# Differential attention with queries on partitions, the two components' rows joined before one weighting

## The diff under test

Scores are now computed with 128 queries on partitions and up to 1024 keys along the columns. A row (32 per head, in the order of `tile_of`) is done in 1 to 4 steps; a step has two exponentials, one per component, each of which also sums its row. The bias of near blocks is added by TensorE, as a product with the identity in two bf16 parts. Two rows (a "half") share a buffer: when both are done, VectorE forms E1 + rho * E2 with rho = -lam * (sum of component 1) / (sum of component 2) per query, a DMA turns the joined rows (`dma_start_transpose`, SBUF to SBUF) so that keys lie on partitions, and TensorE weights them once with V. The rows' common denominator is left to the norm behind, whose EPS is scaled to match. q, k, v and gate of 128 tokens come from one product of 512 columns (a "unit"); norms are over columns, by VectorE and GpSimd, and q and k are turned by DMA. The units of the next head are placed between the steps of this one. The order of work on every engine is fixed by a function, `plan`, from assumed durations. The attention's output is stored as rows in DRAM and turned when the output projection loads it. The tails `tail1` to `tail3`, `row_scales`, `yn_transposes` and the head loops of before go.

```diff
+def stt_cuts(i):
+    nb = tile_of(i) + 1
+    k = -(-nb // 8)
+    return [(nb * q // k, nb * (q + 1) // k) for q in range(k)]
+def dma_cuts(i):
+    cuts = stt_cuts(i)
+    return [(cuts[q][0], cuts[min(q + 1, len(cuts) - 1)][1], min(q + 2, len(cuts))) for q in range(0, len(cuts), 2)]
+def half_rows(g):
+    i = 4 * (g % 16 // 2) + 2 * (g % 2)
+    return i, i + 1
...
+        if h + 1 < HEADS:
+            put("pool", t + 12, "bias", h + 1)
+            for i in range(32):
+                for a in (0, 1):
+                    push(t + 24 + 4.3 * i + 0.9 * a, 0.89, "unit", 32 * (h + 1) + i, a)
+        if h + 2 < HEADS:
+            put("pool", t + 162, "wq", h + 2)
+        for n, (i, s, b0, b1) in enumerate(HSTEPS):
+            p, r = divmod(i, 4)
+            g = 16 * h + 2 * p + r // 2
+            if s == 0 and r % 2 == 0:
+                put("pool", t - 8, "zero", g)
+            e = 0.38 + 0.107 * (b1 - b0)
+            last = b1 == tile_of(i) + 1
+            put("pe", t - 0.9, "scores", h, n)
+            put("act", t, "exp", h, n, 0)
+            put("act", t + e, "exp", h, n, 1)
+            fill(t - 0.3, 1.7 * (2 * e) / 2.47 - (0.4 if last else 0.0))
...
+            put("dve", t + 0.3, "ratio", g)
+            td = t + 1.0
+            for row, ii in enumerate(half_rows(g)):
+                cuts = stt_cuts(ii)
+                for q, (lo, hi) in enumerate(cuts):
+                    td += 0.07 + 0.133 * (hi - lo)
+                    put("dve", td, "mixp", g, row, lo, hi)
+                    if q % 2 or q == len(cuts) - 1:
+                        put("sp", td + 0.3, "turn", g, row, q // 2)
+            for row, ii in enumerate(half_rows(g)):
+                nb = tile_of(ii) + 1
+                for j in range(0, nb, 8):
+                    push(t + 11 + 0.001 * j + 0.1 * row, 0.07 * min(8, nb - j), "pv", g, row, j, min(nb, j + 8), row == 1 and j + 8 >= nb)
+    while pend:
+        t = fill(t, 99) + 0.1
+    return {e: [x[2] for x in sorted(todo[e])] for e in todo}
...
+    E1 = [sb("E1_%d" % i, [128, WROW], BF16) for i in range(3)]
+    E2 = [sb("E2_%d" % i, [128, WROW], BF16) for i in range(2)]
+    PT = [sb("PT%d" % i, [128, WROW], BF16) for i in range(2)]
...
+    sq = sb("sq", [128, 2, 256], BF16)
...
+        for what in PLAN["pe"]:
+            kind = what[0]
+            if kind == "unit":
+                k, part = what[1:]
+                h, i = divmod(k, 32)
+                tb = tile_of(i)
+                bank = k % 6 if k < 32 else 7
+                if part == 0:
+                    if i == 0:
+                        pe.wait_ge(d_wq, 64 * (h + 1))
+                    if k > 32:
+                        pe.wait_ge(s_evict, k)
+                    elif 6 <= k < 32:
+                        pe.wait_ge(s_evict, k - 5)
+                for kk in range(4 * part, 4 * part + 4):
+                    m = pe.matmul(ps[:, bank, :], xT[:, kk, tb * 128:(tb + 1) * 128], wq[:, :, kk, :], start=(kk == 0), stop=(kk == 7))
+                if part:
...
+        if N:
+            pe.wait_ge(s_exp, 2 * N - 1)
+        qs = (32 * h + (i ^ 1)) % 36
...
+        for comp in range(2):
+            for seg, lo, hi in near:
+                c0, at = (lo - (nb - 2)) * 128, (lo - b0 - 4 * seg) * 128
+                for part in range(2):
+                    pe.matmul(ps[:, 2 * slots[comp] + seg, at:at + (hi - lo) * 128], identb[:], bq[h % 2][:, part, c0:c0 + (hi - lo) * 128],
+                              start=(part == 0), stop=False, skip_group_check=True)
+        for seg in range(-(-(b1 - b0) // 4)):
+            lo, hi = b0 + 4 * seg, min(b1, b0 + 4 * seg + 4)
+            for comp in range(2):
+                d = slice(64 * comp, 64 * comp + 64)
+                m = pe.matmul(ps[:, 2 * slots[comp] + seg, 0:(hi - lo) * 128], Q[d, qs * 128:(qs + 1) * 128],
+                              K[h % 2][d, lo * 128:hi * 128], start=(hi <= nb - 2), stop=True, skip_group_check=True)
+        m.then_inc(s_scores, 1)
...
+        if j0 == 0:
+            if row == 0 and g:
+                pe.wait_ge(s_ocopy, g)
+            pe.wait_ge(d_turn[g % 3][row], landed(g, row))
+            if g % 16 == 0:
+                pe.wait_ge(s_values, 16 * (h + 1))
+        c0 = 128 * (1 - row)
+        for kb in range(j0, j1):
+            x0 = row_at(i) + kb * 128
+            m = pe.matmul(ps[:, 6, c0:c0 + 128], PT[g % 2][:, x0:x0 + 128], V[h % 2][:, slot_of(kb), :], start=(kb == 0), stop=(kb == nb - 1))
+        if end:
...
+            if kind == "exp":
+                h, n, comp = what[1:]
...
+                g = 16 * h + 2 * p + r // 2
+                if s == 0 and comp == 0 and r % 2 == 0:
+                    act.wait_ge(s_zero, g + 1)
+                    if g >= 3:
+                        for x in range(2):
+                            act.wait_ge(d_turn[g % 3][x], landed(g - 3, x))
+                    if g >= 2:
+                        act.wait_ge(s_mixp, STT_END[g - 1])
+                if comp == 0:
+                    act.wait_ge(s_scores, N + 1)
+                slot = (2 * N + comp) % 3
+                at = row_at(i)
+                w = (b1 - b0) * 128
+                act.activation(out=(E2[g % 2] if comp else E1[g % 3])[:, at + b0 * 128:at + b1 * 128],
+                               in_=ps[:, 2 * slot:2 * slot + 2, :].rearrange("p a b -> p (a b)")[:, 0:w], func=AF.Exp,
+                               accum_out=acc[:, g % 4, s, 2 - 2 * (r % 2) + comp:3 - 2 * (r % 2) + comp]).then_inc(s_exp, 1)
...
+        for what in PLAN["dve"]:
+            kind = what[0]
+            if kind == "evict":
+                k = what[1]
+                b = k // 2
+                v.wait_ge(s_unit, k + 1)
+                if b >= 2 and k % 2 == 0:
+                    v.wait_ge(s_norm, b - 1)
+                    v.wait_ge(s_square, b - 1)
+                    v.wait_ge(s_silu, b - 1)
+                v.tensor_copy(out=zs[b % 2][:, 1 - k % 2, :], in_=ps[:, k % 6 if k < 32 else 7, :]).then_inc(s_evict, 1)
...
+            elif kind == "ratio":
+                g = what[1]
+                v.wait_ge(s_exp, half_exps(g))
+                v.tensor_reduce(out=dsum[:, g % 4, :], in_=acc[:, g % 4].rearrange("p s c -> p c s"), axis=AX.X, op=ALU.add).then_inc(s_ratio, 1)
...
+            elif kind == "mixp":
+                g, row, lo, hi = what[1:]
+                at = row_at(half_rows(g)[row])
+                x = slice(at + lo * 128, at + hi * 128)
+                v.scalar_tensor_tensor(out=E1[g % 3][:, x], in0=E2[g % 2][:, x], scalar=rho[:, g % 4, 1 - row:2 - row], in1=E1[g % 3][:, x],
+                                       op0=ALU.mult, op1=ALU.add).then_inc(s_mixp, 1)
...
-            sp.dma_start(out=mix_d[8 + h, :, qc * 512:(qc + 1) * 512], in_=yat[n % 2][:]).then_inc(d_yat[n % 2], 16)
+        for what in PLAN["sp"]:
+            if what[0] == "turn":
+                g, row, q = what[1:]
...
+                lo, hi, there = dma_cuts(i)[q]
+                if row == 0 and q == 0 and g >= 2:
+                    sp.wait_ge(s_pv, g - 1)
+                sp.wait_ge(s_mixp, stt_before(g, row) + there)
+                x = slice(row_at(i) + lo * 128, row_at(i) + hi * 128)
+                sp.dma_start_transpose(out=PT[g % 2][:, x].rearrange("p (b q) -> p b q", q=128), in_=E1[g % 3][:, x]).then_inc(d_turn[g % 3][row], 16)
...
```

More of the change, by code:

```diff
@@ L52 @@
 UB = 10
[L53 to L76, removed]
@@ L79, with tile_of, row_steps @@
-NBIAS = sum(biased(*s) is not None for s in STEPS)
-BIAS_BEFORE = [2 * sum(biased(*s) is not None for s in STEPS[:i]) for i in range(NST + 1)]
+HEADS = 8
+WROW = 34 * 128
+def tile_of(i):
+    p, r = divmod(i, 4)
+    return (30 - 2 * p, 2 * p, 31 - 2 * p, 2 * p + 1)[r]
+def row_steps(i):
+    nb = tile_of(i) + 1
+    k = -(-nb // 8)
+    out, b = [], 0
+    for s in range(k):
+        n = (nb - b + k - s - 1) // (k - s)
+        out.append((b, b + n))
+        b += n
+    return out
+HSTEPS = [(i, s, b0, b1) for i in range(32) for s, (b0, b1) in enumerate(row_steps(i))]
@@ new lines, with row_at @@
+NSH = len(HSTEPS)
+ROW_END = {i: n + 1 for n, (i, s, b0, b1) in enumerate(HSTEPS)}
+def row_at(i):
+    p, r = divmod(i, 4)
+    return (32 - 2 * p) * 128 if r % 2 else 0
+def stt_cuts(i):
+    nb = tile_of(i) + 1
+    k = -(-nb // 8)
+    return [(nb * q // k, nb * (q + 1) // k) for q in range(k)]
[5 more added lines that the diff above has]
+    return i, i + 1
@@ new lines, with stt_before, landed, slot_of @@
+STT_END = [0]
+for g_ in range(16 * HEADS):
+    STT_END.append(STT_END[-1] + sum(len(stt_cuts(i)) for i in half_rows(g_)))
+def stt_before(g, row):
+    return STT_END[g] + (len(stt_cuts(half_rows(g)[0])) if row else 0)
+def landed(g, row):
+    return 16 * sum(len(dma_cuts(half_rows(x)[row])) for x in range(g % 3, g + 1, 3))
+def slot_of(t):
+    p = t // 2 if t < 16 else (31 - t) // 2
+    return 4 * p + 2 * (t % 2) + (t >= 16)
+def half_exps(g):
```

(242 more changed lines are left out.)

315 lines of the change are left out of this document (124 added, 191 removed).

## What the kernel has to compute

```python
q = rms_norm(zq, q_norm_gain[l])          # over the 64 channels of a component
k = rms_norm(zk, k_norm_gain[l])
lam = exp(sum(lambda_q1 * lambda_k1)) - exp(sum(lambda_q2 * lambda_k2)) + lam_init
...
s1 = jnp.einsum("bhqd,bhkd->bhqk", q1i, k1).astype(jnp.float32) * scale + bias
s2 = jnp.einsum("bhqd,bhkd->bhqk", q2i, k2).astype(jnp.float32) * scale + bias
p1 = jax.nn.softmax(jnp.where(mask, s1, NEG_INF), axis=-1)
p2 = jax.nn.softmax(jnp.where(mask, s2, NEG_INF), axis=-1)
p = (p1 - lam * p2).astype(vt.dtype)
return jnp.einsum("bhqk,bhkv->bhqv", p, vt)
...
att = rms_norm(att, subln_gain[l]) * (1.0 - lam_init)
y_att = att.reshape(bsz, s, ATT_WIDTH) * jax.nn.silu(g_att)
x = x + jnp.einsum("bse,ed->bsd", jnp.concatenate([y_lru, y_att], axis=-1), w_out[l])
```

## Where the time went without the edit

| | before |
|---|---|
| time, median of 3 runs | 2777.37 us (2771.78 to 2978.93) |
| span of the profiled execution, slowest core | 2773.0 us |
| spans of the 8 cores | 2747.1 to 2773.0 us |
| mean granted TensorE clock, by core | 0.910 to 0.919 |
| TensorE busy | 2182.6 us (79%) |
| ScalarE busy | 1723.5 us (62%) |
| VectorE busy | 1271.3 us (46%) |
| GpSimd busy | 40.1 us (1%) |
| chain that ended last, by engine | PE 55%, DVE 17%, issue 10%, ACT 9%, DMA 7% |

### Profiler output for the unedited kernel

The page is one execution under the profiler, slowest core; times in us unless marked ns, Lnnn a source line. Parts: engine busy times, 40 slices in busy tenths (PEclk is TensorE's granted clock), DMA queues, the critical chain, the costliest instruction groups (busy, mean ns, idle before and its releaser), DMA issues.

```text
span 2773.0 us, 47870 instructions; the slowest of 8 cores (2747.1 to 2773.0 us)
## 1 busy us (share of the span) xinstructions
PE 2182.6 (79%) x15890; PEld 1169.9 (42%) x15890; DVE 1271.3 (46%) x3175; ACT 1723.5 (62%) x2244; POOL 40.1 (1%) x50
## 2 busy tenths in 40 slices
PE   3477777729887889778878897887887888883999
PEld 2333333314454455345445444544544543551444
DVE  4567788753443453453354335435434434430111
ACT  3278788740687679579668346876966876880000
POOL 0000000000000000000000000000000000000000
PEclk9799999979899899889989998998998998996999
DMA  4511121030100100100020001001000000006665
GB/s 145 141 20 27 27 35 27 20 53 1 12 11 5 14 9 7 13 10 7 3 34 7 5 1 18 7 5 16 9 5 3 9 7 1 11 6 149 232 209 201
DMA packets 91639, 105.67 MB, mean 38 GB/s; under 512 B 44771, under 2 KB 72716, under 8 KB 91404
## 3 DMA queue, kind: packets, MB, share of 16 engines
q1 hardware_dynamic: 40748, 68.53, 7.7%
q0 software_dynamic: 46048, 17.30, 5.7%
q10 hardware_dynamic: 4608, 16.78, 1.5%
HBM read 86.34 MB, written 33.57 MB: 43 GB/s over the span
## 4 chain that ended last, share of the span: by engine, by line
PE 55%; DVE 17%; issue 10%; ACT 9%; DMA 7%; DVEq 1%; POOL 0%; ACTq 0%; SPq 0%; POOLq 0%
PE ps L348 16%; PE ps L247 13%; PE ps L327 11%; ACT pt L478 7%; PE ps L367 6%; PE ps L298 4%; DVE ps L640 3%; DVE accs L675 3%; DMA mixc<-mixscr 2%; PE ps L270 2%; PE ps L379 2%; DVE xc L571 2%; DMA wo<-w_out 1%; DVE uu L585 1%; DVE gl L593 1%
## 5 line engine op out<-in xcount | busy, mean ns | idle before, releaser
L478 ACT ACTIVATE pt<-ps 128x1024 bf16<-128x1024 f32 (+3 forms) x1152 | 1025.9, 964 | 231.3 <-DVE ps L640 133.6
L348 PE MATMUL ps<-Vc,pt 128*128 128x129 bf16 x8448 | 716.5, 229 | 77.0 <-DVE accs L675 73.7
L348 PEld LDWEIGHTS ps<-Vc,pt 128*128 128x128 bf16 x8448 | 514.0, 101 | 327.7 <-issue 316.3
L327 PE MATMUL ps<-qT,kT 64*128 64x512 bf16 (+3 forms) x1152 | 437.2, 381 | 141.7 <-ACT pt L478 140.1
L328 PE MATMUL ps<-qT,kT 64*128 64x512 bf16 (+3 forms) x1152 | 445.4, 388 | 0.0
L247 PE MATMUL ps<-xT,wh 128*128 128x512 bf16 x1536 | 366.3, 390 | 9.2 <-DVE yat L712 7.1
L640 DVE TENSOR_TENSOR ps<-ps,biasT 128x256 f32<-128x256 f32 (+1 forms) x624 | 203.9, 376 | 263.4 <-PE ps L328 260.9
L367 PE MATMUL ps<-wo,mixc 128*128 128x512 bf16 x1024 | 224.3, 381 | 47.4 <-DMA wo<-w_out 43.7
L247 PE MATMUL ps<-xT,wl 128*128 128x512 bf16 x1024 | 228.9, 382 | 13.8 <-DMA wl<-w_in 13.8
L247 PEld LDWEIGHTS ps<-xT,wh 128*128 128x128 bf16 x1536 | 153.1, 100 | 200.9 <-issue 31.1
L327 PEld LDWEIGHTS ps<-qT,kT 64*128 64x128 bf16 x1152 | 106.9, 93 | 290.9 <-issue 210.8
(11 more groups left out here) (91 smaller groups left out, 1920.8 us busy)
## 6 DMA issues: line engine op xcount, KB each, us to landing
xa<-x SPq DMA_DIRECT2D x8, 2048.0 KB, 9.7
mixc<-mixscr SPq DMA_DIRECT2D x8, 2048.0 KB, 12.8
xres<-x SPq DMA_DIRECT2D x32, 512.0 KB, 5.5
out<-ores ACTq DMA_DIRECT2D x32, 512.0 KB, 5.4
mixscr<-ylb SPq DMA_DIRECT2D x32, 256.0 KB, 2.3
mixscr<-yat SPq DMA_DIRECT2D x64, 128.0 KB, 1.8
wh<-w_in POOLq DMA_DIRECT2D x24, 256.0 KB, 7.8
wl<-w_in POOLq DMA_DIRECT2D x16, 256.0 KB, 5.4
```

Of the source, the lines that this page charges most:

```text
L327: pe.matmul(ps[:, b, c0:512], kT[0:64, kb * 128:(kb + 1) * 128], qT[0:64, qc * 512 + c0:(qc + 1) * 512], start=True, stop=True)
L348: m = pe.matmul(ps[:, 4 + a // 3, o0:o0 + 129], p_[:, comp, j * 128:(j + 1) * 128], Vc[:, kb, h % 4, 0:129], start=(kb == 0 and a % 3 == 0 ...
L478: act.activation(out=pt[i % NPT][:, :, c0:512], in_=ps[:, b:b + 2, c0:512], func=AF.Exp).then_inc(s_exp, 1)
```

## Measured

Run time went up by 4.8%.

The changed kernel takes 2915.29 us (median of 5 runs, 2886.41 to 2936.37) against 2777.37 us: 1.048 times as long, 95% interval 1.0408 to 1.0551. It is slower; the forecast was 2575 us. The slowest core of its profiled execution spans 2884.9 us, 111.9 us more than before.

A forecast was written before the change was run, and what follows sets the result against it. ScalarE was taken to bound the head stage at 195 us per head: 605 front + 105 first head's exposed loading and projections + 1560 heads + 20 drain + 285 end = 2575 us, range 2450 to 2740.

The forecast's parts named there:

- 187 us of ScalarE's work: Head stage, per head: 171 us of exponentials with their sum reads, plus about 16 us of squares and tanhs.
- 195 us per head for imperfect interleaving: Head stage: ScalarE's 187 us per head raised to 195 us because the interleaving is imperfect; 1560 us in all.
- ScalarE should set the pace: Head stage: with the next head's projections spread over the current head's steps, ScalarE's 187 us per head bounds it.
- 150 to 179 us a head: TensorE per head: projections 55 us, weighting 53, bias products 14, scores 28 to 57; just under ScalarE.
- VectorE's near 150 us: Head stage: VectorE's mixing of the two components, estimated near 150 us per head.
- The rival named: Transposing transfers take 247 us a head at 70 GB/s, TensorE stalls, kernel near 2990 us; slower by over 2%: 0.17.
- 710 us: Start of first scores: front's 605 us plus 105 us exposed, about 20 us of loading and 85 us of first-head projections.
- 285 us: End of the kernel: the output stage, forecast at 285 us in the sum.

## Afterwards

### Why the prediction was wrong

**The main cause.** The forecast took a head to last 195 us: 187 us of ScalarE's work and 8 us for imperfect interleaving. A middle head took 234.5 us. In it run the next head's units (a unit is the projection of q, k, v and gate of 128 tokens, and the work behind it). The work behind the units' products adds 39.6 us to a head: with all of it left out, heads came 194.9 us apart (2606.02 us). GpSimd's part of it carries 25.7 us: with GpSimd's unit work cut to one column, and the work of the other engines as it was, heads came 208.8 us apart and the kernel took 2696.61 us, 219 us less than the changed kernel's median of 2915.29 and 190 less than its fastest run. That alone decides the side: 2696.61 us lies under the 2777.37 us of the kernel before and under the fastest of all its runs, 2765.45 us.

GpSimd is not full (154 us of 236). What counts is where its results stand: the norm of a pair of units takes some 6 us, the square of the output waits behind it, VectorE waits in its fixed order for that square (28.9 us a head), the copy of the next unit out of PSUM waits behind that, TensorE waits for the copy (24.5 us a head) with scores behind it, and ScalarE waits for the scores (60.3 us) and for the copies, which it squares (13.8 us). With GpSimd's unit work cut, these four waits were 5.0, 9.3, 50.0 and 4.3 us.

**The step that failed** is "195 us per head for imperfect interleaving". The sum had no term for GpSimd at all, though the diff gives it the norms, the gates, the value copies, the clearing of the sums and the square, root and store of the output, thirteen operations for every 256 tokens of a head, on an engine with 40.1 us of work in the profile before. The trace of the changed kernel prices them: 1.87 us for a power of 8 columns and 0.6 to 0.8 us for each scaling, 154 us a head.

**"ScalarE should set the pace"** did not hold either: a middle head is 158 us of its work and 77 us of its waits, where the forecast had 187 and 8. The lengths of its instructions were forecast well; in the trace they add up to 186.7 us a head. But their records overlap by some 0.1 us each (an exponential runs from 1499.77 to 1500.46 us, the read of its sum begins at 1500.35 us), so the engine was busy for 158 us only. Taking squares and tanhs from it moved heads by 1.5 us. The hand-over of scores and exponentials was priced far too low: even with no unit work behind the products ScalarE waited 51.3 us of a head of 196 us for scores, since both exponentials of a step wait for all its scores, and the scores for the last exponential but one. So it is luck that the head without that work came out at 194.9 us, as forecast: it is 145 us of ScalarE's work and 51 us of waits.

**TensorE** was forecast at 150 to 179 us a head and was busy for 165 to 170 us. The sum was right, its parts were not: in one middle head the projections took 71 us instead of 55 and the weighting 42 instead of 53, which nearly cancel. VectorE's near 150 us was right (158 us).

**The rival named** (transposing transfers too slow, near 2990 us) had the right side and the wrong cause. A transfer of joined rows landed 4.0 us after its issue in the median, and TensorE waited 27.5 us for turned rows in the whole run. What the rival said would follow did follow: TensorE in a fixed order, scores held up behind a late result; the late result was the copy out of PSUM.

**The tally** of the profiled execution, against 2575 us: the first scores start at 732 instead of 710 us (+22); from there to the last row half, at 2570.45 us, 1838 instead of 1560 us (+278, seven heads with the next head's units beside them, each some 40 us too long); the drain until the output stage at 2593.3 us, 23 instead of 20 us (+3); the output stage 292 instead of 285 us (+7). Together +310 us, which is 2885 us. Compared with the kernel before, almost nothing was won per head, 234.5 us against 236.6 with the products of values, and the first head's projections, 127 us until the first score, came on top.

**Sharing between VectorE and GpSimd.** GpSimd's scaling of q took 398 ns beside the first head's projections, where VectorE does no mixing, and 785 ns in the middle heads beside VectorE's mixing, with single ones up to 1475 ns, which is about one mixing operation (1.04 to 1.30 us) more. Taken one by one, of the 128 scalings of q in four middle heads the 49 with no mixing operation at the same time took 397 ns in the mean and 401 at most, and the 79 that overlapped one by more than 0.1 us took 1026 ns in the mean. The Trainium skill, "SBUF — State Buffer", section "SBUF: two separate sides", says that the two engines share one pair of ports, held for a whole instruction, also by a VectorE operation with two SBUF inputs against a GpSimd operation that reads SBUF. The trace agrees: 397 ns without a mixing operation, 1026 ns beside one. Over all of GpSimd's unit instructions the lengthening is about 31 us of its 154 us a head, an estimate from the lengths with and without a mixing beside them. No run took the mixing away alone, so the part of the 25.7 us that this makes is not known.

**What stays open.** How the remaining 14 us between heads without GpSimd's part (208.8 us) and without all the work behind the products (194.9 us) divide among the squares, sums, gates and turns. The traces show a candidate for about half: without GpSimd's part TensorE waits once at each middle head's start, 5.9 to 9.4 us (7.6 in the mean), for the last turned k of that head, and without the work behind the products it does not. No run took this wait away alone. ScalarE's squares and tanhs were worth 1.5 us while GpSimd's chain was there; they were not taken away without it. No run keeps all of GpSimd's work and only lets the output's square go ahead of the next norm in its order, so how much of the 25.7 us is the order and how much the work is not shown.

### What to carry to other kernels

When work is moved to an idle engine, cost its latency as well as its sum: in engines that work in a fixed order a result that is 6 us late holds up everything queued behind the one who waits for it, here over three engines to the exponentials, though no engine was busy for as much as three quarters of the time. Put results of two different streams (here the next head's norms and this head's output norm) on one slow engine only if neither is waited for by an engine that feeds the other. And when a stage is overlapped with the next, count what stays exposed at its start: 127 us here, with 2 us gained per head to pay for it.

### What the runs showed of the hardware that was not expected

- GpSimd's power of 8 columns took 1.745 us beside the first head's projections, with no mixing on VectorE, while scalings of 128 columns took 0.398 us and those of 256 columns 0.723 us. A power of 2 columns took 0.75 us in the middle heads.
- Leaving out three quarters of the projections' products saved less TensorE time than forecast (36 us): the granted clock of a middle head fell from 0.88 to 0.65 on one core and 0.75 on another, and busy time from 167 to 155 and 146 us. In the changed kernel's last head, with 129.62 us busy of 202, it was 0.73. These means lie between the two levels of 1.2 and 2.4 GHz (0.5 and 1).
- Turning joined rows from SBUF to SBUF (384 transfers) took 4.0 us from issue to landing in the median, 8.9 us at the longest, and TensorE waited 27.5 us for them in the whole run.
